# Filler products on constants ahead of TensorE's waits, and row sums spread by six products

**Profile.** The page is one execution under the profiler, slowest core; times in us unless marked ns, Lnnn a source line. Parts: engine busy times, 40 slices in busy tenths (PEclk is TensorE's granted clock), DMA queues, the critical chain, the costliest instruction groups (busy, mean ns, idle before and its releaser), DMA issues.

```text
span 1346.0 us, 17724 instructions
## 1 busy us (share of the span) xinstructions
PE 1189.2 (88%) x7087; PEld 776.4 (58%) x7087; DVE 472.1 (35%) x1000; ACT 380.4 (28%) x785; POOL 113.4 (8%) x138
## 2 busy tenths in 40 slices
PE   7999998699999877788999998799899999787783
PEld 6999897568644422233779984473686544333231
DVE  2662217657630000001931208726667400000006
ACT  4021324841112211111333316733421122111114
POOL 0000003100011111100300110000000011111100
PEclk9999999999799999988999998998999899999887
DMA  8132132841699999996421406166403999999953
GB/s 336 48 110 91 51 98 72 286 157 47 281 379 406 424 426 425 426 415 239 139 94 48 179 25 192 52 214 196 160 32 156 390 402 416 426 425 426 425 220 147
DMA packets 101170, 318.99 MB, mean 237 GB/s; under 512 B 23246, under 2 KB 56158, under 8 KB 76522
## 3 DMA queue, kind: packets, MB, share of 16 engines
q1 hardware_dynamic: 88154, 287.63, 54.9%
q0 software_dynamic: 12944, 30.36, 5.9%
HBM read 302.23 MB, written 31.44 MB: 248 GB/s over the span
## 4 chain that ended last, share of the span: by engine, by line
PE 57%; DMA 23%; DVE 13%; ACT 4%; issue 2%; SPq 1%; DVEq 0%; POOLq 0%; ACTq 0%
DMA weight_ring<-in_w_up_dram 19%; PE ps L842 9%; PE ps L844 9%; PE ps L843 9%; PE ps L1124 8%; PE ps L1146 3%; PE ps L821 2%; DVE work L2652 2%; DVE small L2658 1%; DMA work<-stream_rows,ints 1%; PE ps L863 1%; SPq L507 1%; PE ps L1103 1%; PE ps L1209 1%; PE ps L1580 1%
## 5 line engine op out<-in xcount | busy, mean ns | idle before, releaser
L2447 DVE TENSOR_TENSOR work<-ps,work 128x256 f32<-128x256 f32 x32 | 13.6, 425 | 412.7 <-ACT work L1888 412.7
L1124 PE MATMUL ps<-weight_ring,work 128*64 128x512 f32 x512 | 120.5, 618 | 25.6 <-DMA weight_ring<-in_w_up_dram 25.5
L1124 PE MATMUL ps<-expert_weights,work 128*64 128x512 f32 x448 | 107.7, 630 | 22.3 <-DMA expert_weights<-in_w_up_dram 22.3
L844 PE MATMUL ps<-mix_cols_r,weight_ring_r 128*128 128x272 f32 x352 | 101.8, 289 | 0.0
L1124 PEld LDWEIGHTS ps<-weight_ring,work 128*64 128x64 f32 x512 | 41.3, 141 | 103.2 <-issue 76.9
L1124 PEld LDWEIGHTS ps<-expert_weights,work 128*64 128x64 f32 x448 | 34.7, 143 | 94.0 <-issue 57.9
L843 PE MATMUL ps<-weight_ring_r,mix_cols_r 128*128 128x384 f32 x256 | 86.3, 337 | 0.0
L1888 ACT ACTIVATE work<-ps 128x256 f32<-128x256 f32 x32 | 12.3, 383 | 245.9 <-PE ps L1124 245.9
L1898 ACT ACTIVATE work<-ps,small 128x512 f32<-128x512 f32 x64 | 40.5, 683 | 123.4 <-PE ps L1146 119.9
L1146 PE MATMUL ps<-mix_cols,work 128*64 128x512 f32 x256 | 58.5, 597 | 9.1 <-DVE work L2449 7.3
L1146 PE MATMUL ps<-expert_weights,work 128*64 128x512 f32 x240 | 58.5, 597 | 9.1 <-DVE work L2449 7.3
(11 more groups left out here) (481 smaller groups left out, 2286.5 us busy)
## 6 DMA issues: line engine op xcount, KB each, us to landing
weight_ring<-in_w_up_dram SPq DMA_DIRECT2D x64, 1024.0 KB, 17.8
expert_weights<-in_w_up_dram SPq DMA_DIRECT2D x56, 1024.0 KB, 17.7
mix_cols<-in_w_down_dram SPq DMA_DIRECT2D x32, 1024.0 KB, 21.0
expert_weights<-in_w_down_dram SPq DMA_DIRECT2D x30, 1024.0 KB, 21.1
weight_ring<-in_w_in_a_dram SPq DMA_DIRECT2D x8, 1536.0 KB, 6.3
weight_ring<-in_w_kv_shared_dram SPq DMA_DIRECT2D x4, 1536.0 KB, 8.9
expert_weights<-expert_rows SPq DMA_DIRECT2D x6, 1024.0 KB, 8.6
weight_ring<-in_w_o_dram SPq DMA_DIRECT2D x3, 1536.0 KB, 6.9
```

The source lines that it names most:

```text
L844: return mm(o, a_lo, b_r, start=False, stop=(k == KD - 1))
L1124: last = mm(bank(0, rows=(t.start, t.stop)), xgT[:, k, t], up[j][k], start=(k == 0), stop=(k == KD - 1))
```

**Starting point.**

| what | value |
|---|---|
| timed runs, median | 1357.0 us |
| profiled execution, its own time | 1347.66 us |
| span of the profiled execution | 1346.0 us |
| mean granted TensorE clock | 0.957 |
| PE busy / DVE / ACT / POOL | 1189.2 / 472.1 / 380.4 / 113.4 us |
| HBM over the span | 248 GB/s |
| chain that ended last: PE / DMA / DVE / ACT | 57% / 23% / 13% / 4% |
| granted clock, 205 to 208 us and 208 to 211 us (retention) | 0.63, 0.80 |
| granted clock, 360 to 365 us and 1045 to 1050 us (routing) | 0.50, 0.50 |
| granted clock, 804 to 816 us (heads begin) | 0.50 |
| granted clock, 910 to 918 us (pages end) | 0.50 |
| granted clock, 942 to 946 us (memory attention, layer 1) | 0.63 |
| `keep_clock`, matmul records | 94, 592 ns each in the middle |
| row sums (L1568), matmul records | 24, 588 ns each in the middle |

**Computes.**

```python
# layer 0: retention (6 heads) beside memory attention (4 heads over 256 tokens)
h = x @ w_in_a;  q, k, v, g, mq = split(h)
tok = head_norm(retention(rotary(q), rotary(k), v, state)) * silu(g)
# layer 1: forgetting attention (12 heads of 64), the samples over cached pages
k, v, logf = split(x @ w_kv_shared);  q, mq = split(x @ w_in_b)
tok = softmax(q k^T * scale + c_q - c_k, causal) v       # c = cumulative sum of logf
# both layers
mem = softmax(mq mk^T * scale) mv
x = layer_norm(alpha * x + concat(tok, mem) @ w_o)
# 4 groups x 8 experts: best group, two experts in it, SwiGLU experts
x = layer_norm(alpha * x + hierarchical_moe(x))
```

**Change tried.**

`keep_clock` gets a third argument, the first column, so that it can be half as long. Calls are added at the waits below, and the calls in the routing stage are moved and cut from 7 products to 5 per layer. The row sums use one product over all 128 output rows where two had 64 rows each; their left operand is now spelled out by a copy of the identity on VectorE.

```diff
-            def keep_clock(b, n):
+            def keep_clock(b, n, lo=0):
                 for _ in range(n):
-                    mm(bank(b), ident, const_t[:, 0:512], start=True, stop=True)
+                    mm(bank(b, lo, 512), ident, const_t[:, lo:512], start=True, stop=True)
...  memory attention
+                keep_clock(6, 3 - 2 * l)
                 turn(0)
                 mem_logits(l, 2)
+                if l:
+                    keep_clock(6, 2)
                 values(0)
...
                 pe.sem_inc(S("tok_done"), 1)
+                if l == 0:
+                    keep_clock(7, 2)
                 pe.wait_ge(S("mk_in"), 16 * DB * (l + 1))
...  routing
                 pe.wait_ge(S("wo_ev"), 10 * l + 8)
-                keep_clock(7 - 2 * l, 4)
                 router_tile(l, NT - 2)
+                keep_clock(7 - 2 * l, 2)
                 cols_of(2 * l + 1, NT - 1)
                 router_tile(l, NT - 1)
+                keep_clock(7 - 2 * l, 1)
                 pe.wait_ge(S("places"), 4 * l + 1)
                 slots_of(l, 0, 3)
+                pe.wait_ge(S("wo_ev"), 10 * l + 10)
+                keep_clock(5 + 2 * l, 1)
                 pe.wait_ge(S("onehot"), 2 * l + 2)
...
                 slots_of(l, 3, NT).then_inc(S("slot_mm"), 1)
-                pe.wait_ge(S("wo_ev"), 10 * l + 10)
-                keep_clock(5 + 2 * l, 3)
+                keep_clock(5 + 2 * l, 1)
                 pe.wait_ge(S("places"), 4 * l + 3)
...  retention
+            pe.wait_ge(S("tm_ev"), A_END)
+            keep_clock(5, 1)
             pe.wait_ge(S("fm_ev"), 2)
...
             front(0)
-            pe.wait_ge(S("tm_ev"), A_END)
             rows_before_samples()
+            pe.wait_ge(S("rsm"), 1)
+            keep_clock(0, 2)
             pe.wait_ge(S("s_pre"), 2)
...
             def sample_state(h):
+                if h == 1:
+                    keep_clock(3, 2)
...
             pe.wait_ge(S("rkd"), 2 * ST)
+            keep_clock(2, 1)
+            keep_clock(3, 1, 256)
             pe.wait_ge(S("rcp"), 2 * ST)
...  heads
             turn_c()
+            keep_clock(6, 1)
+            keep_clock(6, 1, 256)
             pe.wait_ge(S("fm_ev"), 10)
...
             for s in range(FH + 2):
+                if s == 1:
+                    pe.wait_ge(S("fnb_cp"), 3)
+                    keep_clock(7, 2)
+                if s == FH:
+                    pe.wait_ge(S("fp_s"), 3 * FH)
+                    keep_clock(0, 2)
+                if s > FH:
+                    keep_clock(0, 1, 256)
...  pages
             def row_sums(p):
-                for r in range(2):
-                    last = mm(bank(4 + p % 4, rows=(64 * r, 64 * r + 64)),
-                              ident[0:FH, 2 * p + r:2 * p + r + 1].broadcast_to([FH, FD]), rsum_cols[0:FH], start=True,
-                              stop=True)
-                last.then_inc(S("tk_mm"), 1)
+                mm(bank(4 + p % 4), kT[0:FH, p, 0:P], rsum_cols[0:FH], start=True, stop=True).then_inc(S("tk_mm"), 1)
...
             for p in range(FH // 2):
+                if p < 4:
+                    keep_clock(4 + p, 1, 256 * (p % 2))
                 row_sums(p)
...  VectorE, after the last head's logits
+                    dve.wait_ge(S("fp_s"), 3 * FH)
+                    v.tensor_copy(kT[0:FH, :, 0:P].rearrange("p a (r d) -> p a r d", r=2),
+                                  bc(ident[0:FH, 0:FH].rearrange("p (a r) -> p a r", r=2).unsqueeze(3), [FH, 6, 2, FD]))
```

**Outcome.**

| | median | lowest to highest | executions |
|---|---|---|---|
| before | 1354.12 us | 1347.76 to 1360.88 | 20 |
| after | 1364.24 us | 1353.62 to 1372.35 | 20 |

A forecast was written before the change was run, and what follows sets the result against it. Where the change acts, TensorE trading short products with VectorE and ScalarE was taken to bound the kernel, in the expert stage weight streaming. Terms summed to -16 us, 4 taken back left -12: 1345 us, range 1335 to 1356.

The forecast's parts named there:

- Routing: Routing stages of both layers: half-clock products speed up, one of three half-speed fillers is left, first expert pair earlier; -5 us.
- The hole in the weight stream: Weight stream at the expert stage: earlier first pairs return the hole, 0.55 of 5 us in layer 0, a little less in layer 1.
- Pages: Page row sums: little gained by six products, four fillers add 2.6 us, the half clock behind goes; net -2.5 us.
- Heads: Start of the heads: at full clock 12 us of chained products shrink to 6, fillers fit in waits; -5, and -1 at their end.
- Retention: Retention: the clock, 0.63 for 3 us and then 0.80, was to improve; -1.5 us.
- Memory attention: Memory attention: -1 us, since only layer 1 had a low clock there.
- The way to the other side: Clock drops at the same places, some 12 half-speed fillers on the chain, 3 us saved in routing: near 1367 us; slower 0.06.
- drops that move: Whole kernel: allowance of 4 us taken back for fillers that outlast their waits and clock drops that only move.

**Why the prediction was wrong.**

The prediction was 12 us faster, 1345 us; the kernel became 9 us slower, 1364.24 us. (Of the 19 us between the two times, 3 are the starting point: the forecast was counted from 1357.0 us, the median of three executions, and twenty gave 1354.12.) The main cause is the routing stage: with its fillers redistributed alone, the kernel took 1365.03 us against 1354.74 us (ratio 1.0083, 1.0060 to 1.0106, 11 us), and the stage grew in each layer from 32.7 to 36.4 us. There the granted clock was low on the last slot products and on the six fillers behind them, where before it was low ahead of them: in layer 0 they took 4.48 and 7.90 us in place of 2.31 and 5.40. The change in the pages adds some 7 us (1.0054, 1.0024 to 1.0083), most of it by its fillers. Everything else in the change gains 9 us (0.9935, 0.9905 to 0.9965). Together 11 + 7 - 9 is 9 us, which is what was measured; each term is uncertain by 3 to 4 us, so that it comes out to the microsecond is luck.

- **Routing, forecast as 5 us faster: the wrong sign, and the step that failed.** The argument was that products at half clock would speed up, that two of three half-speed fillers would leave the chain, and that the first pair of experts could start some 6 us earlier. In the profile of the changed kernel it started 3.4 and 4.8 us later, counted from the end of the output projection. The argument looked at the fillers that were there as a cost and not at what they had prevented. With the four fillers ahead of the fourth router tile gone, TensorE stood idle for 2.60 us and the clock fell there, so the tile took 3.60 us and not 1.87. In layer 0 of the changed kernel the clock was back at full in 360 to 365 us, fell again, and was at 0.52 and 0.50 in 370 to 380 us. That stretch held the last slot products (4.48 us, before 2.31) and the six fillers ahead of the experts (7.90 us, before 5.40, both from start to end). Before, the one low stretch ended ahead of the last slot products; after, a second one lies over them and over the six fillers. So the part of the stage ahead of the last slot products became 0.2 to 1.3 us shorter, which is all that came of the forecast gain, and the part from there to the experts grew from 10.1 us to 14.7 and 15.1. Taking the block of four apart, without the rest, cost 6 us (1.0045, 1.0018 to 1.0072), and nearly all that the stage grew by lies ahead of the last slot products. Thinning the block of three, without the rest, gained nothing (1.0012, 0.9988 to 1.0036): the part ahead became 2 to 4 us shorter, the part behind 4.4 us longer.
- **The hole in the weight stream, forecast to close: it grew.** The DMA share was 0.45 in 385 to 390 us; after it was 0.73 there and 0.21 in the next 5 us. The limit itself was read rightly: from the middle of the expert stage the chain is weight loads. The expert stage took 238.0 us before and 238.2 after, so a first pair that starts late moves the whole stream. In the profiled executions the first long wait for weights in layer 0 starts at 451.9 us before and at 457.6 us after.
- **Pages, forecast as 2.5 us faster: 7 us slower.** The step that failed is that the half clock behind the row sums goes away. That the six products of 128 rows take as long as twelve of 64 was right: 6.30 and 6.29 us, and alone they moved the total by 1.0020 (0.9992 to 1.0047). The Trainium skill, TensorE: Matmul & The Clock Gate, Part 3, says that products on different column tiles of the array run at the same time. The trace agrees: one product over 128 rows took 1.05 us, and the twelve over 64 rows took 6.29 us, half of what twelve one after the other would. The fillers were priced at 2.6 us and all stand on the chain, but the low stretch only moved. In the changed kernel it fell on the row sums and fillers themselves (14.1 us together, before 6.29), with only the pages changed on the values behind (3.59 us, before 3.54).
- **Heads, forecast as 6 us faster: 2 us.** 71.65 and 71.7 us against mostly 73.7. That the low stretch gives way was partly right: it lasted from 817 to 824 us in the kernel after, from 803 to 820 us before. That the fillers fit in waits was not: four of them take 4.85 us on the chain, two of these 3.56 us at half clock.
- **Retention, forecast as 1.5 us faster: right for the prompt, 1.65 us, and too small in all.** The samples of retention ran at half clock in four of six profiles without the fillers (17.8 to 18.8 us) and in neither profile with them (13.75 us). The profile before was one of the two without this drop, so nothing in it asked for the term.
- **Memory attention, forecast as 1 us faster: 2.1 us slower in layer 0, nothing in layer 1.** Three fillers at half clock (4.35 us) fill more than the wait, and two more stand directly ahead of the keys.
- **The way to the other side** was named: the clock still drops at the same places, twelve fillers run at half speed on the chain, 1367 us. The median was 1364.24 us, but the nearness is partly luck: twelve fillers at 1.6 us are 19 us, which does not lead to 1367, and in routing the costly drop came at a new place. It was given a chance of 0.06, because the sum priced the fillers at full clock or at nothing and took back only 4 us for drops that move.

What stays open: why, with the block of four taken apart and the block of three kept, the clock stayed low in one stretch in layer 0 and fell twice in layer 1. The size of the pages' loss is loose: 7 us in timed runs (3 to 11), 2.3 and 5.6 us in two profiles. And the growth of the two routing stages, 7.4 us together on average, covers only part of the 11 us (8 to 14) that the routing change costs. The two profiles with the whole routing change are also the only two of eight with a drop of the clock in the projections of layer 1, which the change does not touch. Whether the moved fillers bring that drop on, by what they change ahead of it, or whether it fell there by chance, no run shows.

**What to carry to other kernels.**

A filler that does not end within its wait is paid at once, 0.87 us for 512 float32 columns at full clock and about 1.8 us at half (3.56 us for two); what it buys is known only from where the clock falls next. Before taking a block of fillers apart, ask what stands behind it and which chain the next low stretch would hit, and try each place by itself: here the fillers of three stages gained 9 us together, and those of two others lost 18. Where the clock decides, read the same stage in several profiles, as one profile can lack a drop that most others have: the samples of retention had it in four of six.

**What the runs showed of the hardware that was not expected.**

The clock also fell with TensorE busy without a gap. In the profiled execution of the kernel after, in a dense run of split projection products that the change does not touch, the granted clock was 0.57 over 16 us in which the engine was busy for all 16:

```profile
792.00:808.00 16.00, 16.00 (x91) 13.84 (x91) 0.79 (x5) 0.00 (x0) 0.00 (x0) 0.57 0.00 0
```

The kernel before held 1.00 from 780 to 800 us in its profiled execution, in the same stage. The execution with routing changed alone had such a drop at the same place, at 794 to 808 us; the other six profiled executions had none. It costs some 4 to 7 us: the stretch from the last expert product of layer 0 to the heads took 188.7 and 187.0 us in these two profiles, 181.4 to 183.8 us in the six others. It is one reason why two profiles 22.5 us apart stand for kernels 9 us apart. How often it comes in executions of one kernel was not recorded. That low stretches as such differ between executions of one kernel is: over the twenty of the kernel after, the mean granted clock ran from 0.952 to 0.970, the slowest (1372.35 us) at the lowest and the fastest (1353.62 us) at the highest. The Trainium skill, TensorE: Matmul & The Clock Gate, Part 1, says that the slow level is the default and that activity lifts it. The drops behind idle gaps in routing agree with that (2.60 us idle, then 0.50); this one, in a stretch with no idle time, does not, and the measurement stands. The row sums are a second such place: in the kernel before, TensorE was busy without a gap from 904 to 918 us, and the clock fell at 909 us, among the row sums, to 0.50.
